# Hybrid decoder block, one core: another order for the first loads and products of the value projection

## The chip, the cores and the metric

One core of one Trainium2 chip. The metric is the device time of one execution in microseconds (us); the kernel before was run three times. Engines: PE (TensorE, matrix products), DVE (VectorE), ACT (ScalarE), POOL (GpSimd) and SP, which here only issues DMA loads. PEld is PE's loading of the stationary operand, which overlaps its products.

## The reference, cut to what matters

All arrays are f32. The block is a mixer (retention and RG-LRU heads), cross-attention into 256 memory tokens, and a gated convolutional FFN. The change touches the value projection of the memory, which the kernel computes first:

```
memn = rms_norm(mem, norm_mem_g[l])                 # mem: 256 x 2048
k = (memn @ wk).reshape(B, M, XA_HEADS, XA_HEAD_DIM)
v = (memn @ wv).reshape(B, M, XA_HEADS, XA_HEAD_DIM)  # wv: 2048 x 2048
```

The root-mean-square factor of a memory row is taken out of the product and multiplied in afterwards; only the gain `norm_mem_g` is multiplied in before it.

## The kernel before, in words

Every large product is made from two parts of each operand. A weight `w` becomes `whi`, a copy rounded to the format that PE multiplies in one pass, and `wlo = w - whi`; the activations become the same pair. A product is then three: hi by hi, hi by lo, lo by hi. All three go to the same place in PSUM.

**The stream of panels.** All weights lie in HBM as one stream of panels of 128x1024 (512 KB) in the order of use. SP loads them into four slots of `raw`. ACT makes `whi` of a panel (a copy, `split` at L527), DVE makes `wlo` (`split` at L877), and PE uses both. SP loads a slot anew once DVE has counted `lo_done` for it (L236 and L237); ACT overwrites a slot of `whi` once PE has counted `panels_used`. So PE, ACT, DVE and SP go round the four slots behind one another.

**The value projection** comes first (panels 0 to 31, `for n in range(16)` on PE). In a step PE uses two panels, which hold four tiles of 128 rows of K by 512 columns; for each tile and each half of the 256 tokens it makes three products of 128x512, so a step has 24 products (`wide`). `WIDE_ORDER` lists pairs (g, kp): columns g*512 and rows kp*512. The order of the first four steps is (0,0), (0,1), (0,2), (1,0), so the first three steps read 12 of the 16 tiles of the transposed memory.

**The transposed memory** lands in `kT` in six pieces (`MEM_PIECES`: tiles 0; 1; 2 and 3; 4 to 7; 8 to 11; 12 to 15). ACT multiplies a tile by its column of the gain and rounds it (`mem_hi`, L563), DVE computes the rest (`mem_lo`, L926). The gain is a column of `par`, which ACT loads at the very start (L555). PE waits for tiles with `mt_lo` in `first_use`.

**The first loads** are written out by hand. SP issues memory piece 0, the left half of panel 0, piece 1, the right half of panel 0, piece 2, panel 1, piece 3, panels 2 and 3, piece 4, and then the loop over the slots. ACT issues `par` at the start, piece 5 after the panels of step 0, and the rows of the memory (`vbuf`, `gel`, 1 MB each), which the mean squares need, after steps 1 and 2. POOL sets `ones` and at once loads `ident` and the positions. ACT and DVE work through the splits and the memory tiles in a fixed order of their own, the same as that of SP's loads.

**Afterwards** come the key projection and everything else; all of it is issued in program order on PE and takes its panels from the same stream.

Of the kernel before, what the change touches and what calls it, by code (L numbers as in the profile page):

```python
# [34 lines left out]
P = 128  # L35
# [78 lines left out]

def build(nc, stream, cols, xin, memin, xt_in, memt_in, pos, gates, decay, ident_in, gfin_in, out):
    with ExitStack() as ctx:
# [3 lines left out]
        def sem(name):  # L120
            return ctx.enter_context(nc.semaphore(name))
# [38 lines left out]
        gw = dmask[:, 0, :]  # L160
        xstage = scr[:, 0:2, :]
        row_mem = csr[:, 0, :]
        zout = vm
# [40 lines left out]
        def f32(ap):  # L204
            return ap.bitcast(F32)

        def two(bank):
            return bank.rearrange("p (a b) -> p a b", a=2)
# [5 lines left out]
        def _(sp):  # L214
# [16 lines left out]
            load_panel(3)  # L231
            load_mem(4)
            with sp.Fori(1, NC // 2) as m:
# [25 lines left out]
        def _(pe):  # L259
# [71 lines left out]
            def first_use(n, kt, s, k):  # L331

                pe.wait_ge(mt_lo, kt + 1)
                if n + s + k == 0:
                    pe.wait_ge(ktile_lo, 1)
                elif k == 0 or n + s == 0:
                    pe.wait_ge(lo_done, 2 * n + s + 1)

            for n in range(16):
                g, kp = WIDE_ORDER[n % 8]  # L340
                wide(n // 2, n % 2, mixT, range(4 * kp, 4 * kp + 4), 2 * g, kp == 0, kp == 3,
                     (lambda: vm_at(n)) if n in (7, 12) else None,
                     (lambda kt, s, k: first_use(n, kt, s, k)) if n in (0, 1, 2, 6) else None)

# [174 lines left out]
        def _(act):  # L519
# [38 lines left out]
            act.wait_ge(par_in, 16)  # L558

            def mem_hi(r):  # L560
                act.wait_ge(mem_in[r], 16)
                for f in range(*MEM_PIECES[r]):
                    A(mixT[:, f, 0, :], kT[:, f, :], ACT.Copy, scale=par[:, O_GM + f:O_GM + f + 1]).then_inc(mt_hi, 1)  # L563

            def first(s, c0=0):
                act.wait_ge(raw_landed[s], 16)
                A(whi[:, s, c0:], raw[:, s, c0:], ACT.Copy).then_inc(hi_done, 1)
# [12 lines left out]

# [12 lines left out]

            def load_last_mem():
                k0, k1 = MEM_PIECES[5]
                act.dma_start(kT[:, k0:k1, :], memt_in[:, k0:k1, :]).then_inc(mem_in[5], 16)

# [7 lines left out]
            def sines():  # L605
# [265 lines left out]
        def _(dve):  # L871
# [48 lines left out]

            dve.wait_ge(par_in, 16)

            def mem_lo(r):
                for f in range(*MEM_PIECES[r]):
                    dve.wait_ge(mt_hi, f + 1)
                    V.scalar_tensor_tensor(out=mixT[:, f, 1, :], in0=kT[:, f, :], scalar=par[:, O_GM + f:O_GM + f + 1],  # L926
                                           in1=f32(mixT[:, f, 0, :]), op0=ALU.mult, op1=ALU.subtract).then_inc(mt_lo, 1)

            def first(s, c0=0):
                dve.wait_ge(hi_done, s + 1)  # L930
                V.tensor_tensor(wlo[:, s, c0:], raw[:, s, c0:], f32(whi[:, s, c0:]), ALU.subtract).then_inc(lo_done, 1)  # L931

            mem_lo(0)
            dve.wait_ge(ktile_hi, 1)
            V.tensor_tensor(wlo[:, 0, :CG], raw[:, 0, :CG], f32(whi[:, 0, :CG]), ALU.subtract).then_inc(ktile_lo, 1)  # L935
            mem_lo(1)
            first(0, CG)
            mem_lo(2)
            first(1)
            mem_lo(3)  # L940
            first(2)
            first(3)

            def rms(n):
# [74 lines left out]
            side = {0: lambda: mem_lo(4), 2: lambda: mem_lo(5), (5, 2): lambda: rms(0), 7: lambda: read_row(0, row_mem),  # L1019
                    (2, 2): abs_lambda, (4, 2): log_sigmoid, (7, 2): log_sigmoid_end, (8, 2): angles,  # L1020
# [365 lines left out]


def decays():

# [20 lines left out]

def wide_stream(w, parts=(0, 1, 2, 3)):
    c = wide_chunks(w)
    return np.stack([c[parts[kp], 2 * i + g] for i in range(c.shape[1] // 2) for g, kp in WIDE_ORDER])

# [6 lines left out]
def weight_stream(a):  # L1421
# [11 lines left out]
    parts = [wide_stream(a["xa_wv"][0]), narrow_chunks(a["xa_wk"][0]), yu, wide_stream(v), heads,  # L1433
             wide_stream(a["w_out"][0], (2, 3, 0, 1)), narrow_chunks(a["xa_wq"][0]), wide_stream(a["xa_wo"][0])] + ffn
# [42 lines left out]
```

## Time and profile before

| | us |
|---|---|
| median of 3 runs | 1511.31 (1510.90 to 1511.93) |
| the profiled execution, its time | 1510.21 |
| the profiled execution, its span | 1508.4 |
| PE busy in the span | 1493.1 |
| DVE busy | 1076.9 |
| ACT busy | 818.1 |
| DMA | 288.88 MB, 192 GB/s on average |

The span goes from the first to the last instruction of the profiled execution; its time has 1.8 us more. All times below count from the start of the span. In the rows, `x3` is a count of instructions, and a name in brackets after `idle before` says what ended the idle time ahead of the instruction. A row of the timeline merges instructions of the same kind that follow one another: its first number is the start of the first, its second the time until the end of the last. Matrix products overlap, so the distance from one start to the next is the time that one costs, and not its own length.

### The profile page before, as it was taken

How to read it: one execution, taken by the hardware profiler on the slowest of the kernel's cores; microseconds unless marked ns; L12 is line 12 of the kernel's file. 1: busy time of each engine (PE TensorE's matmuls, PEld its weight loads, DVE VectorE, ACT ScalarE, POOL GpSimd, SP SyncE). 2: the span in 40 equal slices, each digit the busy share in tenths (PEclk: the TensorE clock that was granted, in tenths of full speed). 3: DMA queues.
4: the chain of work that ended last, by engine and by line, in shares of the span. 5: the costliest groups of instructions: out<-in, count | busy, mean ns of one | idle time of the engine just before them, and what ended most of it. 6: DMA issues, size and time to landing. Idle time of an engine off the chain costs nothing.

```text
span 1508.4 us, 24165 instructions
## 1 busy us (share of the span) xinstructions
PE 1493.1 (99%) x7908; PEld 1280.1 (85%) x7908; DVE 1076.9 (71%) x1576; ACT 818.1 (54%) x1184; POOL 2.9 (0%) x9
## 2 busy tenths in 40 slices
PE   8999999999999999999999999999999999999997
PEld 6888888888888888888888888888888888888886
DVE  5756676788887556665568777777777777777876
ACT  5644478745555546544566454454545555454654
POOL 0000000000000000000000000000000000000000
PEclk9999999999999999999999999999999999999999
DMA  8756655665557554445546655655555556555554
GB/s 307 271 193 219 208 177 190 201 201 167 176 167 240 179 187 160 155 149 195 187 164 199 190 194 187 192 185 194 192 185 195 184 190 195 193 183 191 185 194 139
DMA packets 80314, 288.88 MB, mean 192 GB/s; under 512 B 8928, under 2 KB 10464, under 8 KB 79376
## 3 DMA queue, kind: packets, MB, share of 16 engines
q1 hardware_dynamic: 76320, 276.33, 56.0%
q10 hardware_dynamic: 3456, 8.64, 1.7%
q0 software_dynamic: 496, 3.34, 0.6%
q8 instruction: 27, 0.44, 0.1%
q14 instruction: 15, 0.12, 0.0%
HBM read 286.18 MB, written 2.10 MB: 191 GB/s over the span
## 4 chain that ended last, share of the span: by engine, by line
PE 97%; DVE 1%; ACT 1%; DMA 0%; issue 0%; SPq 0%; ACTq 0%; DVEq 0%
PE ps L261 96%; PE ps L318 0%; DMA raw<-in_stream 0%; DVE wlo L877 0%; ACT whi L527 0%; DVE vm L1354 0%; DVE xres L1364 0%; PE ps L390 0%; ACT scr L761 0%; ACT scr L854 0%; DVE sm_ L1223 0%; DVE xres L1327 0%; SPq L217 0%; DVE wlo L931 0%; ACT vm L867 0%
## 5 line engine op out<-in xcount | busy, mean ns | idle before, releaser
L261 PE MATMUL ps<-xT,whi 128*128 128x512 f32 x2304 | 727.5, 397 | 0.2
L877 DVE TENSOR_TENSOR wlo<-raw,whi 128x1024 fp32r<-128x1024 f32 x516 | 623.3, 1222 | 129.5 <-ACT whi L527 120.0
L527 ACT ACTIVATE whi<-raw 128x1024 fp32r<-128x1024 f32 x516 | 531.7, 1050 | 227.5 <-PE ps L261 220.9
L261 PEld LDWEIGHTS ps<-xT,wlo 128*128 128x128 f32 x2304 | 432.8, 188 | 102.1
L261 PE MATMUL ps<-whi,mixT 128*128 128x512 f32 x1472 | 461.1, 391 | 7.2 <-DVE wlo L935 5.8
L261 PE MATMUL ps<-xT,wlo 128*128 128x256 f32 x2304 | 453.0, 278 | 0.0
L261 PEld LDWEIGHTS ps<-xT,whi 128*128 128x128 f32 x2304 | 352.6, 189 | 2.3 <-DVE wlo L877 0.8
L261 PEld LDWEIGHTS ps<-whi,mixT 128*128 128x128 f32 x1472 | 277.3, 188 | 65.6 <-DVE mixT L926 5.8
L261 PE MATMUL ps<-wlo,mixT 128*128 128x512 f32 x736 | 287.2, 390 | 0.0
L542 ACT ACTIVATE hl<-ps 128x256 f32<-128x256 f32 x160 | 61.1, 382 | 236.7 <-PE ps L261 236.6
L895 DVE TENSOR_TENSOR tmp<-ps,hl 128x256 f32<-128x256 f32 x160 | 67.8, 424 | 146.1 <-ACT hl L542 145.8
L261 PEld LDWEIGHTS ps<-wlo,mixT 128*128 128x128 f32 x736 | 138.8, 189 | 27.9
L1327 DVE TENSOR_TENSOR xres<-ps,xres 128x512 f32<-128x512 f32 x84 | 54.1, 686 | 60.5 <-PE ps L261 59.2
L1290 DVE SCALAR_TENSOR_TENSOR tmp<-tmp,par 128x255 f32<-128x255 f32 (+1 forms) x176 | 84.6, 481 | 11.1 <-DVE tmp L1290 1.5
L261 PE MATMUL ps<-mixT,whi 128*128 128x512 f32 x256 | 80.4, 395 | 0.0
L815 ACT ACTIVATE tmp<-tmp,par 128x256 f32<-128x256 f32 x88 | 53.0, 603 | 18.7 <-DVE tmp L1283 17.8
L261 PEld LDWEIGHTS ps<-mixT,wlo 128*128 128x128 f32 x256 | 48.1, 188 | 11.4
L824 ACT ACTIVATE mixT<-scr 128x256 fp32r<-128x256 f32 x44 | 18.4, 418 | 68.5 <-DVE scr L1300 39.1
L261 PE MATMUL ps<-mixT,wlo 128*128 128x256 f32 x256 | 50.3, 278 | 0.0
L261 PE MATMUL ps<-whi,xT 128*128 128x512 f32 x128 | 39.9, 391 | 0.0
L1283 DVE TENSOR_TENSOR tmp<-tmp,row 128x256 f32<-128x256 f32 x88 | 37.5, 426 | 3.0
L261 PEld LDWEIGHTS ps<-mixT,whi 128*128 128x128 f32 x256 | 39.1, 189 | 0.1
(173 smaller groups left out, 637.4 us busy)
## 6 DMA issues: line engine op xcount, KB each, us to landing
raw<-in_stream SPq DMA_DIRECT2D x519, 512.0 KB, 3.4
xres<-in_xin ACTq DMA_DIRECT2D x2, 1024.0 KB, 6.9
scr<-in_xt_in ACTq DMA_DIRECT2D x8, 256.0 KB, 3.6
xres<-in_xin POOLq DMA_DIRECT2D x1, 2048.0 KB, 12.0
out_x<-vm SPq DMA_DIRECT2D x4, 512.0 KB, 3.1
kT<-in_memt_in SPq DMA_DIRECT2D x2, 512.0 KB, 8.7
vbuf<-in_memin ACTq DMA_DIRECT2D x1, 1024.0 KB, 9.4
gel<-in_memin ACTq DMA_DIRECT2D x1, 1024.0 KB, 7.4
```

Source lines behind the costliest of these rows:

```text
L261: return nc.tensor.matmul(o, l, r, start=start, stop=stop, skip_group_check=True)
L527: A(whi[:, 2 * pr + s, :], raw[:, 2 * pr + s, :], ACT.Copy).then_inc(hi_done, 1)
L542: A(hl[:, pr, :], ps[:, 4 + pr, T:], ACT.Copy).then_inc(hl_copied, 1)
L815: A(tmp[:, 2 + ab, :], tmp[:, ab, :], ACT.Identity, scale=par[:, ds(4 * u + (O_FC + 2), 1)], bias=par[:, ds(4 * u + (O_FC + 3), 1)]).then_ ...
L824: A(mixT[:, k0 + k, 0, :], hold[:, k % 2, :], ACT.Copy).then_inc(hh_hi, 1)
L877: V.tensor_tensor(wlo[:, 2 * pr + s, :], raw[:, 2 * pr + s, :], f32(whi[:, 2 * pr + s, :]), ALU.subtract).then_inc(lo_done, 1)
L895: return V.tensor_tensor(dst, ps[:, 4 + pr, :T], hl[:, pr, :], ALU.add)
L1283: V.tensor_tensor(tmp[:, ab, :], tmp[:, 5, :], row[:], ALU.mult).then_inc(up_ready, 1)
L1290: ins = V.scalar_tensor_tensor(out=tmp[:, 2 + ab, sh:], in0=tmp[:, ab, :T - sh], scalar=par[:, ds(4 * u + (O_FC + tap), 1)], in1=tmp[:, 2 ...
L1327: V.tensor_tensor(x, ps[:, 2 * (n % 2) + tt, :], x, ALU.add).then_inc(fin_added, 1)
```

## The change

1. **The order of steps.** `VM_ORDER` takes the place of `WIDE_ORDER` for the value projection: (0,0), (1,0), (0,1), (1,1), (0,2), (1,2), (0,3), (1,3). The first two steps use the same four tiles of the memory, the next two the next four, and so on. The stream of panels is laid out accordingly. The number of products stays.
2. **The first two steps** (`opening(0)`, `opening(1)`). For each tile of K the six products come in another order: the four that need only `whi` first (activations hi, then lo), then the two with `wlo`. PE waits for `whi` alone, then for the low part of the memory tile, then for `wlo`.
3. **Loads.** The first tile of the memory and the gain come together from a new array (`first_in`, 128x272, 136 KB) into `hl`, by ACT's first load; `par` is ACT's second, and is waited for only after the opening. SP issues the left half of panel 0, piece 1, the right half of panel 0, piece 2, the two halves of panel 1, panels 2 and 3, piece 3. Pieces 4 and 5 are loaded by ACT, inside steps 0 and 1; their tiles are made in steps 2 and 4 (before: 0 and 2). POOL's two loads wait until panel 1 has landed.
4. **Products of ones.** As soon as `ones` is set, PE multiplies `ones` by `ones` nine times (`WARM`), into a bank that nothing reads before it is written again.

```diff
+VM_ORDER = ((0, 0), (1, 0), (0, 1), (1, 1), (0, 2), (1, 2), (0, 3), (1, 3))
+WARM = 9
...
+        first_mem = hl[:].rearrange("p a b -> p (a b)")[:, :KT + T]
...
-            load_mem(0)
-            sp.dma_start(raw[:, 0, :CG], stream[0, :, :CG]).then_inc(ktile_landed, 16)
-            load_mem(1)
-            sp.dma_start(raw[:, 0, CG:], stream[0, :, CG:]).then_inc(raw_landed[0], 16)
-            load_mem(2)
-            load_panel(1)
-            load_mem(3)
+            load_halves(0, lambda: load_mem(1))
+            load_mem(2)
+            load_halves(1)
             load_panel(2)
             load_panel(3)
-            load_mem(4)
+            load_mem(3)
...
+            pool.wait_ge(raw_landed[1], 16)
             pool.dma_start(ident[:], ident_in).then_inc(ident_in_s, 16)
...
+            def opening(g):
+
+                for kt in range(4):
+                    s, w = 2 * g + kt // 2, slice(kt % 2 * CG, (kt % 2 + 1) * CG)
+                    x_hi, x_lo = ([mixT[:, kt, j, tt * P:(tt + 1) * P] for tt in range(TT)] for j in range(2))
+                    if g == 0:
+                        pe.wait_ge(mt_hi, kt + 1)
+                    pe.wait_ge(half_hi if g + kt % 2 == 0 else hi_done, s + 1)
+                    for tt in range(TT):
+                        mm(ps[:, 2 * g + tt, :], x_hi[tt], whi[:, s, w], kt == 0, False)
+                    if g == 0:
+                        pe.wait_ge(mt_lo, kt + 1)
+                    for tt in range(TT):
+                        mm(ps[:, 2 * g + tt, :], x_lo[tt], whi[:, s, w], False, False)
+                    pe.wait_ge(half_lo if g + kt % 2 == 0 else lo_done, s + 1)
+                    for tt in range(TT):
+                        last = mm(ps[:, 2 * g + tt, :], x_hi[tt], wlo[:, s, w], False, False)
+                    if kt % 2:
+                        last.then_inc(panels_used, 1)
+
+            pe.wait_ge(ones_set, 1)
+            for i in range(WARM):
+                mm(bankA[:, :P], ones[:], ones[:], True, True)
+            opening(0)
+            opening(1)
+            for n in range(2, 16):
+                g, kp = VM_ORDER[n % 8]
...
+            act.dma_start(first_mem, first_in).then_inc(mem_in[0], 16)
             act.dma_start(par[:, :O_FC], cols[:, :O_FC]).then_inc(par_in, 16)
...
             mem_hi(0)
-            act.wait_ge(ktile_landed, 16)
-            A(whi[:, 0, :CG], raw[:, 0, :CG], ACT.Copy).then_inc(ktile_hi, 1)
+            first_half(0, 0)
             mem_hi(1)
-            first(0, CG)
+            first_half(0, 1)
             mem_hi(2)
-            first(1)
-            mem_hi(3)
+            first_half(1, 0)
+            first_half(1, 1)
             first(2)
             first(3)
+            mem_hi(3)
+            act.wait_ge(par_in, 16)
...
-            side = {0: lambda: mem_hi(4), (0, 2): load_last_mem, 2: lambda: mem_hi(5), 3: lam_exp, (8, 2): load_taps,
-                    12: sines}
+            side = {0: lambda: load_mem(4), 1: lambda: load_mem(5), 2: lambda: mem_hi(4), 3: lam_exp,
+                    4: lambda: mem_hi(5), (8, 2): load_taps, 12: sines}
```

DVE's order changes like ACT's (`mem_lo` for `mem_hi`, the low part of a half or panel for its high part).

PE at its very start. `mixT` holds the memory tiles (hi and lo), `ps` is PSUM; the names after `waits` are semaphores. Before:

```order
L261 MATMUL ps<-whi,mixT 128x512 [waits ktile_lo,mt_lo]
L261 MATMUL ps<-wlo,mixT 128x512
L261 MATMUL ps<-whi,mixT 128x512 x2
L261 MATMUL ps<-wlo,mixT 128x512
L261 MATMUL ps<-whi,mixT 128x512
L261 MATMUL ps<-whi,mixT 128x512 [waits lo_done,mt_lo]
```

And now:

```order
L271 MATMUL ps<-ones 128x128 [waits ones_set]
L271 MATMUL ps<-ones 128x128 x8
L271 MATMUL ps<-whi,mixT 128x512 [waits half_hi,mt_hi]
L271 MATMUL ps<-whi,mixT 128x512
L271 MATMUL ps<-whi,mixT 128x512 [waits mt_lo]
L271 MATMUL ps<-whi,mixT 128x512
L271 MATMUL ps<-wlo,mixT 128x512 [waits half_lo]
L271 MATMUL ps<-wlo,mixT 128x512
L271 MATMUL ps<-whi,mixT 128x512 [waits hi_done,mt_hi]
```

The nine products of ones stand ahead, and the first four products of a tile no longer wait for a low part of the weights.

ACT from its first memory tile to the first split of the loop (`kT` and, now, `hl` hold memory tiles as they landed). Before:

```order
L563 ACTIVATE mixT<-kT,par 128x256 [waits mem_in0,par_in,chain_a]
L571 ACTIVATE whi<-raw 128x512 [waits ktile_landed]
L563 ACTIVATE mixT<-kT,par 128x256 [waits mem_in1]
L567 ACTIVATE whi<-raw 128x512 [waits raw_landed0]
L563 ACTIVATE mixT<-kT,par 128x256 [waits mem_in2]
L563 ACTIVATE mixT<-kT,par 128x256
L567 ACTIVATE whi<-raw 128x1024 [waits raw_landed1]
L563 ACTIVATE mixT<-kT,par 128x256 [waits mem_in3]
L563 ACTIVATE mixT<-kT,par 128x256 x3
L567 ACTIVATE whi<-raw 128x1024 [waits raw_landed2]
L567 ACTIVATE whi<-raw 128x1024 [waits raw_landed3]
L527 ACTIVATE whi<-raw 128x1024 [waits panels_used,raw_landed0]
```

And now:

```order
L596 ACTIVATE mixT<-hl 128x256 [waits mem_in0,chain_a]
L601 ACTIVATE whi<-raw 128x512 [waits half_landed0]
L596 ACTIVATE mixT<-kT,hl 128x256 [waits mem_in1]
L601 ACTIVATE whi<-raw 128x512 [waits raw_landed0]
L596 ACTIVATE mixT<-kT,hl 128x256 [waits mem_in2]
L596 ACTIVATE mixT<-kT,hl 128x256
L601 ACTIVATE whi<-raw 128x512 [waits half_landed1]
L601 ACTIVATE whi<-raw 128x512 [waits raw_landed1]
L605 ACTIVATE whi<-raw 128x1024 [waits raw_landed2]
L605 ACTIVATE whi<-raw 128x1024 [waits raw_landed3]
L596 ACTIVATE mixT<-kT,hl 128x256 [waits mem_in3]
L596 ACTIVATE mixT<-kT,hl 128x256 x3
```

Panel 1 is made in two halves, and the four tiles of piece 3 moved behind panels 2 and 3; panel 4 (slot 0 again) is next in both.

SP's loads, before:

```order
L217 DMA kT<-in_memt_in 128x256
L224 DMA raw<-in_stream 128x512
L217 DMA kT<-in_memt_in 128x256
L226 DMA raw<-in_stream 128x512
L217 DMA kT<-in_memt_in 128x512
L220 DMA raw<-in_stream 128x1024
L217 DMA kT<-in_memt_in 128x1024
L220 DMA raw<-in_stream 128x1024 x2
L217 DMA kT<-in_memt_in 128x1024
```

And now:

```order
L231 DMA raw<-in_stream 128x512
L224 DMA kT<-in_memt_in 128x256
L234 DMA raw<-in_stream 128x512
L224 DMA kT<-in_memt_in 128x512
L231 DMA raw<-in_stream 128x512
L234 DMA raw<-in_stream 128x512
L227 DMA raw<-in_stream 128x1024 x2
L224 DMA kT<-in_memt_in 128x1024
```

The first tile went to ACT's queue, one piece of 512 KB left the list, and the other one is now behind panels 2 and 3.

## Rows read from the trace of the kernel before

**Rows 1.** The page: span, busy time, and the chain that ended last.

```profile
span 1508.4 us, 24165 instructions
...
PE 1493.1 (99%) x7908; PEld 1280.1 (85%) x7908; DVE 1076.9 (71%) x1576; ACT 818.1 (54%) x1184; POOL 2.9 (0%) x9
...
PE 97%; DVE 1%; ACT 1%; DMA 0%; issue 0%; SPq 0%; ACTq 0%; DVEq 0%
```

**Rows 2.** Waits of PE over the whole span: total us, times, longest us.

```profile
PE ps L261 <- DVE wlo L935: 5.8, 1, 5.8
PE ps L261 <- DVE wlo L931: 1.3, 1, 1.3
```

**Rows 3.** Timeline of PE: start us, us, instruction.

```profile
5.83 0.76 PE L261 MATMUL ps<-whi,mixT 128*128 128x512 f32 x1 [5.83 <-DVE wlo L935]
...
10.65 0.43 PE L261 MATMUL ps<-wlo,mixT 128*128 128x512 f32 x1
10.92 0.40 PE L261 MATMUL ps<-whi,mixT 128*128 128x512 f32 x1
12.57 0.47 PE L261 MATMUL ps<-whi,mixT 128*128 128x512 f32 x1 [1.25 <-DVE wlo L931]
...
20.73 0.62 PE L261 MATMUL ps<-whi,mixT 128*128 128x512 f32 x2
...
50.88 0.60 PE L261 MATMUL ps<-tmp,ones 128*128 128x128 f32 x4
51.24 0.48 PE L261 MATMUL ps<-whi,mixT 128*128 128x512 f32 x1
```

**Rows 4.** Windows: stretch us, busy PE, PEld, DVE, ACT, POOL (x), PEclk, DMA share, GB/s.

```profile
5.80:10.90 5.10, 4.99 (x11) 3.53 (x12) 2.06 (x4) 2.84 (x5) 0.00 (x0) 1.00 0.97 345
12.57:20.73 8.16, 8.16 (x36) 6.57 (x36) 6.82 (x12) 6.04 (x10) 0.00 (x0) 1.00 0.89 334
```

**Rows 5.** Timeline of ACT.

```profile
3.83 0.51 ACT L563 ACTIVATE mixT<-kT,par 128x256 fp32r<-128x256 f32 x1 [1.13 <-DMA par<-in_cols]
4.33 0.63 ACT L571 ACTIVATE whi<-raw 128x512 fp32r<-128x512 f32 x1
6.12 0.51 ACT L563 ACTIVATE mixT<-kT,par 128x256 fp32r<-128x256 f32 x1 [1.16 <-DMA kT<-in_memt_in]
7.30 0.63 ACT L567 ACTIVATE whi<-raw 128x512 fp32r<-128x512 f32 x1 [0.68 <-DMA raw<-in_stream]
8.82 0.91 ACT L563 ACTIVATE mixT<-kT,par 128x256 fp32r<-128x256 f32 x2 [0.89 <-DMA kT<-in_memt_in]
10.10 1.06 ACT L567 ACTIVATE whi<-raw 128x1024 fp32r<-128x1024 f32 x1 [0.37 <-DMA raw<-in_stream]
11.37 1.71 ACT L563 ACTIVATE mixT<-kT,par 128x256 fp32r<-128x256 f32 x4 [0.20 <-DMA kT<-in_memt_in]
12.98 2.02 ACT L567 ACTIVATE whi<-raw 128x1024 fp32r<-128x1024 f32 x2
16.54 1.06 ACT L527 ACTIVATE whi<-raw 128x1024 fp32r<-128x1024 f32 x1 [1.55 <-DMA raw<-in_stream]
...
31.16 1.06 ACT L527 ACTIVATE whi<-raw 128x1024 fp32r<-128x1024 f32 x1 [1.90 <-DMA raw<-in_stream]
```

**Rows 6.** Timeline of DVE.

```profile
11.19 1.23 DVE L931 TENSOR_TENSOR wlo<-raw,whi 128x1024 fp32r<-128x1024 f32 x1 [0.94 <-ACT whi L567]
...
17.70 1.23 DVE L877 TENSOR_TENSOR wlo<-raw,whi 128x1024 fp32r<-128x1024 f32 x1 [1.29 <-ACT whi L527]
...
32.25 1.23 DVE L877 TENSOR_TENSOR wlo<-raw,whi 128x1024 fp32r<-128x1024 f32 x1 [1.69 <-ACT whi L527]
```

**Rows 7.** DMA traffic in 3:8 us (first row) and 9.3:15.3 us (second row).

```profile
DMA packets 764, 1.44 MB, mean 288 GB/s; under 512 B 111, under 2 KB 277, under 8 KB 764
...
DMA packets 687, 2.49 MB, mean 415 GB/s; under 512 B 79, under 2 KB 79, under 8 KB 687
```

**Rows 8.** Timeline of SP and POOL at the start.

```profile
0.75 0.40 SPq L217 DMA_DIRECT2D kT<-in_memt_in  x1
1.20 0.43 SPq L224 DMA_DIRECT2D raw<-in_stream  x1
...
0.74 0.20 POOL L248 MEMSET ones<- 128x128 f32 x1 [0.29 <-POOLq L1470]
```

More of the change, by code:

```diff
@@ L112, in leave, with build @@
         self.n, self.reg, self.per = 0, 0, 0
-def build(nc, stream, cols, xin, memin, xt_in, memt_in, pos, gates, decay, ident_in, gfin_in, out):
+def build(nc, stream, cols, xin, memin, xt_in, memt_in, first_in, pos, gates, decay, ident_in, gfin_in, out):
     with ExitStack() as ctx:
@@ L172, in build @@
         hl_copied = sem("hl_copied")
-        ktile_landed, ktile_hi, ktile_lo = sem("ktile_landed"), sem("ktile_hi"), sem("ktile_lo")
+        half_landed = [sem(f"half_landed{i}") for i in range(2)]
+        half_hi, half_lo = sem("half_hi"), sem("half_lo")
         par_in, ident_in_s, pos_in, mask_in, fpar_in = (sem(n) for n in ("par_in", "id_in", "pos_in", "mask_in", "fpar_in"))
@@ L205, in f32, with mem_tile @@
             return ap.bitcast(F32)
+        def mem_tile(f):
+            return kT[:, f, :] if f else first_mem[:, KT:]
         def two(bank):
@@ L562, in mem_hi, with first_half, first @@
                 for f in range(*MEM_PIECES[r]):
-                    A(mixT[:, f, 0, :], kT[:, f, :], ACT.Copy, scale=par[:, O_GM + f:O_GM + f + 1]).then_inc(mt_hi, 1)
-            def first(s, c0=0):
+                    A(mixT[:, f, 0, :], mem_tile(f), ACT.Copy, scale=first_mem[:, f:f + 1]).then_inc(mt_hi, 1)
+            def first_half(s, half):
+                act.wait_ge((half_landed, raw_landed)[half][s], 16)
+                w = slice(half * CG, (half + 1) * CG)
+                A(whi[:, s, w], raw[:, s, w], ACT.Copy).then_inc((half_hi, hi_done)[half], 1)
+            def first(s):
                 act.wait_ge(raw_landed[s], 16)
-                A(whi[:, s, c0:], raw[:, s, c0:], ACT.Copy).then_inc(hi_done, 1)
+                A(whi[:, s, :], raw[:, s, :], ACT.Copy).then_inc(hi_done, 1)
             mem_hi(0)
-            act.wait_ge(ktile_landed, 16)
-            A(whi[:, 0, :CG], raw[:, 0, :CG], ACT.Copy).then_inc(ktile_hi, 1)
+            first_half(0, 0)
             mem_hi(1)
-            first(0, CG)
+            first_half(0, 1)
             mem_hi(2)
-            first(1)
-            mem_hi(3)
+            first_half(1, 0)
+            first_half(1, 1)
             first(2)
             first(3)
+            mem_hi(3)
+            act.wait_ge(par_in, 16)
             def row_squares(rows, tt, landed):
@@ L925, in mem_lo, with first_half, first @@
                     dve.wait_ge(mt_hi, f + 1)
-                    V.scalar_tensor_tensor(out=mixT[:, f, 1, :], in0=kT[:, f, :], scalar=par[:, O_GM + f:O_GM + f + 1],
+                    V.scalar_tensor_tensor(out=mixT[:, f, 1, :], in0=mem_tile(f), scalar=first_mem[:, f:f + 1],
                                            in1=f32(mixT[:, f, 0, :]), op0=ALU.mult, op1=ALU.subtract).then_inc(mt_lo, 1)
-            def first(s, c0=0):
+            def first_half(s, half):
+                dve.wait_ge((half_hi, hi_done)[half], s + 1)
+                w = slice(half * CG, (half + 1) * CG)
+                ins = V.tensor_tensor(wlo[:, s, w], raw[:, s, w], f32(whi[:, s, w]), ALU.subtract)
+                ins.then_inc((half_lo, lo_done)[half], 1)
+            def first(s):
                 dve.wait_ge(hi_done, s + 1)
-                V.tensor_tensor(wlo[:, s, c0:], raw[:, s, c0:], f32(whi[:, s, c0:]), ALU.subtract).then_inc(lo_done, 1)
+                V.tensor_tensor(wlo[:, s, :], raw[:, s, :], f32(whi[:, s, :]), ALU.subtract).then_inc(lo_done, 1)
             mem_lo(0)
-            dve.wait_ge(ktile_hi, 1)
-            V.tensor_tensor(wlo[:, 0, :CG], raw[:, 0, :CG], f32(whi[:, 0, :CG]), ALU.subtract).then_inc(ktile_lo, 1)
+            first_half(0, 0)
             mem_lo(1)
-            first(0, CG)
+            first_half(0, 1)
             mem_lo(2)
-            first(1)
-            mem_lo(3)
+            first_half(1, 0)
+            first_half(1, 1)
             first(2)
             first(3)
+            mem_lo(3)
+            dve.wait_ge(par_in, 16)
             def rms(n):
@@ L1017, in vm_out @@
                                     None, ALU.mult)
-            side = {0: lambda: mem_lo(4), 2: lambda: mem_lo(5), (5, 2): lambda: rms(0), 7: lambda: read_row(0, row_mem),
+            side = {2: lambda: mem_lo(4), 4: lambda: mem_lo(5), (5, 2): lambda: rms(0), 7: lambda: read_row(0, row_mem),
                     (2, 2): abs_lambda, (4, 2): log_sigmoid, (7, 2): log_sigmoid_end, (8, 2): angles,
@@ L1385, in two_pi_parts, with first_tile @@
     return parts + [float(np.float32(rest))]
+def first_tile(gain, memt):
+    return np.ascontiguousarray(np.concatenate([gain.reshape(KT, P).T, memt[:, 0, :]], 1))
 def decays():
@@ L1408, in wide_chunks, with wide_stream @@
     return w.reshape(k // 512, 4, P, n // CG, CG).transpose(0, 3, 2, 1, 4).reshape(k // 512, n // CG, P, 4 * CG)
-def wide_stream(w, parts=(0, 1, 2, 3)):
+def wide_stream(w, parts=(0, 1, 2, 3), order=WIDE_ORDER):
     c = wide_chunks(w)
-    return np.stack([c[parts[kp], 2 * i + g] for i in range(c.shape[1] // 2) for g, kp in WIDE_ORDER])
+    return np.stack([c[parts[kp], 2 * i + g] for i in range(c.shape[1] // 2) for g, kp in order])
 def transposed(x):
```

24 lines of the change are left out of this document (12 added, 12 removed).

## The prediction
> **What bounds the kernel now.** The page comes first: PE is busy for 1493.1 of 1508.4 us, and the chain that ended last is PE for 97% [rows 1]. The list of PE's waits says where the rest is: over the whole span PE waits twice, 5.8 us ahead of its first product and 1.3 us ahead of its 13th [rows 2]. After 12.57 us it never waits again. So the change can gain only in the first 13 us, and lose wherever a wait appears later.
>
> PE's timeline [rows 3] gives the prices. From 12.57 to 20.73 us there are 36 products in 8.16 us without a pause [rows 4]: 0.2267 us each, PE's higher clock. From 5.83 to 10.92 us only 11 follow one another in 5.1 us [rows 4], pauses included; two in a row there start 0.43 us apart, which is the lower clock (1.2 GHz against 2.4). The rows from 10.65 to 10.92 already lie 0.27 us apart: the clock rose about 4.9 us after PE began. The column PEclk reads 1.00 over this stretch too, so I read the clock from the distances.
>
> I count in one quantity: **when PE starts its 49th product of 128x512**, the first of step 2. Before it is at 20.73 us (product 13 at 12.57 plus 36 x 0.2267). From there both kernels have the same number of products left, so this moment's shift is the gain, unless a new wait appears.
>
> ACT's timeline shows why PE started late: ACT waits for a landing in front of nearly every piece until 11.37 us, and again at 16.54 us [rows 5]. The opening is bound by the DMA, in the order in which the loads are issued. From 3 to 8 us it moves 288 GB/s, from 9.3 to 15.3 us 415 GB/s [rows 7]. A load of 512 KB (524 kB in the units of GB/s) costs 1.82 us at the first rate and 1.26 at the second; the pieces at 10.10 and 11.37 us [rows 5] are 1.27 apart, which fits. I call a load ready when ACT can start on it.
>
> **The change, part by part.**
>
> *The first product.* Before: ready 3.83, a tile 0.50, a half panel 0.63 (ACT), its low part (DVE), PE at 5.83. Now PE needs only the high part. The first load has 136 KB instead of 68.5, up to 0.24 us more at 288 GB/s, so ACT starts at 3.8 to 4.3, say 4.1; tile and half end at 5.25 and PE begins near 5.3, 0.5 us earlier. The half panel's place in front saves SP 0.45 us of issue time [rows 8]. The Trainium skill ("DMA: Bandwidth & Descriptors", section on issuing engines not being separate DMA queues) says that loads from SP, ACT and GpSimd share the same 16 DMA engines, and that issuing from another one saves only sequencer time. By that rule the move to ACT's queue makes no bytes come sooner, so the first half lands hardly before it did; counting SP's and ACT's queues as separate would put PE's first product 0.4 us earlier, and would not change the sum, which a later load decides.
>
> *Products of ones.* `ones` is set at 0.94 us [rows 8]. Two such products cost 0.36 us at the high clock (50.88 to 51.24 [rows 3]), so nine cost 9 x 0.36 = 3.2 us at the low one: PE is busy from 1.0 to 4.3. If they count, the clock rises 4.9 us after 1.0, at 5.9, and not after 5.3. They cost nothing, since PE has nothing else to do; if they ran past 5.3 they would delay it.
>
> *The opening, tile by tile.* Each K tile is six products, 1.36 us at the high clock. Tiles 0 and 1 follow their halves of panel 0 (before ready at 7.30; now without POOL's 192 KB ahead, which cost 0.5 at 415 and 0.68 at 288 GB/s, about 6.6) and end near 8.5. Piece 2 was ready at 8.82, now 8.1; with 0.91 for its two tiles and 0.63 for the half panel, tile 2 starts at 9.7 and tile 3 ends at 12.4. PE has waited some 1.2 us by then.
>
> *Bound A, panel 2.* Before it would be ready at 11.37 + 1.27 = 12.64. Piece 3 (1.26) and POOL's loads (0.5 to 0.68) no longer lie ahead; panel 1 in halves may cost up to 1.82 - 1.26 = 0.56 more. So 10.7 to 11.4, high part done by 12.0 to 12.4. Step 1 starts at 12.4 with four products (0.91) that need no low part; that is there at 13.4 (0.10 + 1.23 on DVE [rows 6], 0.14 to PE), which costs 0.1. Step 1 takes 24 x 0.2267 = 5.44 and ends at 17.9 (17.4 to 18.3).
>
> *Bound B, panel 4.* PE needs its low part for step 2. It was ready at 16.54. Only piece 4 has left the list ahead of it (POOL's loads are delayed until panel 1 has landed, near 9 us, and still pass before it): 1.24 to 1.79 us less, plus 0 to 0.56 for the halves. So 14.75 to 15.9. I take 15.3, near the lower price of a load (1.24), since at this place the stream runs at the fast rate and what is gone is one such load. Piece 3 now comes just before, at 14.0, and its four tiles take ACT 1.61 (11.37 to 12.98). Then the split of panel 4: 1.16 to DVE's start (16.54 to 17.70), 1.23 on DVE, 0.14 to PE. Sum 14.0 + 1.61 + 1.16 + 1.23 + 0.14 = **18.2 us** (17.6 to 18.8 over the ends). ACT's queue has room: panel 3's high part is done by 13.5.
>
> B ends last, with A close behind. Step 2 starts at 18.2 and not 20.73: **2.5 us gained** (1.9 to 3.1 from B alone).
>
> *After that.* Panel 5 follows 1.3 us after panel 4, and PE needs it 2.72 us later. Pieces 4 and 5, now issued by ACT near 16.5 and 19.3, are made in steps 2 and 4, in each case one step of 5.44 us ahead of their use as before; their four tiles (1.6 us on either engine) fit beside two splits (2.1 on ACT, 2.5 on DVE). `ident`, the positions and `par` come later, but ahead of their uses at 49 us and beyond. Cost nothing each, as long as the landings hold.
>
> The span then is 1508.4 - 2.5 = 1505.9, the profiled time 1507.7. The median of the runs lies 1.1 above the profiled execution's time, and shifts alike: 1511.3 - 2.5 = **1508.8 us**.
>
> **The rivals.**
>
> 1. *The products of ones do nothing* (they end a microsecond before the real ones, and the clock starts its count anew). For it: no row shows such a gap at the low clock before. Against: the shorter pauses at the low clock, and 1.25 us at the high one [rows 3], did no harm. Then tiles 0 and 1 take 12 x 0.43 from 5.3 to 10.4, tiles 2 and 3 to 13.2, step 1 to 18.6: 2.1 gained, 1509.2. The skill's "TensorE: Matmul & The Clock Gate" (Part 1) says that the moment of the rise shifts from run to run; that would move only tiles 0 and 1.
> 2. *The DMA gains more than bytes.* POOL's loads lay in the slow stretch; if they made it slow, all loads from piece 1 on come 0.5 to 1.0 us earlier than I have them. A and B both move to 17.2 to 17.6: 3.1 to 3.6 gained, 1508.0.
> 3. *A bulk load holds up a panel: slower.* Between 16 and 21 us ACT now issues piece 4, piece 5 and 1 MB of memory rows, where before there was one piece less. Before, panel 9 was ready only at 31.16 after a wait of 1.90 [rows 5]; its low part ended at 33.48 [rows 6], and PE needed it 60 products after 20.73, at 34.33. The slack was 0.85 us. If both pieces (1.05 MB, 3.6 us at 288 GB/s) pass ahead of one panel in addition to the rows, it comes 3.6 later and PE stalls 2.8, which already turns the gain into a loss of 0.3; anything of the rows beyond that adds to it. With 3.5 of stall: 1512.3. Against it: the panels concerned are issued before the rows this time.
> 4. *The change shows nothing*: the wait only moves from product 13 to panel 4, worse than B's late end (ready at 16.5 as before, since the stream is bound by something other than bytes). Then 15.2 + 4.14 = 19.4: 1.3 gained, 1510.0.
>
> **How the numbers follow.** A measurement of this kernel can tell about 0.2%, 3.0 us, from no change, so the forecast itself counts as the same. Forecast case: 0.68 (a third of it beyond 3.0 us gained, with the noise of a median of few runs). Rival 1: 0.10. Rival 2: 0.12, mostly beyond. Rival 3: 0.05, of which 0.03 beyond +0.2% and the rest on either side of no change. Rival 4: 0.05. Faster: 0.22 + 0.11 = 0.33; slower: 0.04; same: 0.63. The range reaches from rival 2 (1507.4, with its early end 3.6 and the noise) to just past rival 4 (1510.4); it leaves out rival 3 and the tails.
>
> **What the changed profile would show.** PE's 49th product of 128x512 at 18.2 us, with a wait of a few tenths for a low part of L916 just before it (B), and waits of about a microsecond in all between tiles 1 and 3 of the opening. First product near 5.3; distances of 0.43 us only until about 5.9. ACT starting on panel 4 behind the tiles of piece 3, near 15.6. The key projection beginning 2.5 us earlier than before. The prediction is wrong if PE waits anywhere after step 2; if the distances stay at 0.43 until 10 us, rival 1 holds; if ACT starts on panel 2 before 10.5, rival 2; if it starts on panel 4 after 16.5, rival 4.

## The result

| | before | changed |
|---|---|---|
| median, us | 1510.9 (1509.62 to 1511.93, 7 runs) | 1505.77 (1505.65 to 1506.23, 7 runs) |
| profiled execution: time, span | 1510.21, 1508.4 | 1505.75, 1504.0 |

The ratio of the times is 0.9966 (95% interval 0.9956 to 0.9977): 5.1 us less, where 2.5 was forecast. The two profiled executions lie 4.5 us apart. The measured time is 1.6 us below the low end of the range that was given.

PE's waits in the changed kernel, over the whole span (total us, times, longest):

```profile
PE ps L271 <- POOL ones L257: 1.0, 1, 1.0
PE ps L271 <- ACT whi L601: 0.2, 1, 0.2
```

The two waits of [rows 2] are gone. What is left lies ahead of the first real product. PE's timeline of the changed kernel (`x18` are the nine products of ones: each leaves two records in the trace, where a product of the rounded parts leaves one):

```profile
1.00 4.21 PE L271 MATMUL ps<-ones 128*128 128x128 f32 x18 [1.00 <-POOL ones L257]
5.37 1.20 PE L271 MATMUL ps<-whi,mixT 128*128 128x512 f32 x4 [0.16 <-ACT whi L601]
6.41 0.63 PE L271 MATMUL ps<-wlo,mixT 128*128 128x512 f32 x2
6.88 1.07 PE L271 MATMUL ps<-whi,mixT 128*128 128x512 f32 x4
...
10.96 1.07 PE L271 MATMUL ps<-whi,mixT 128*128 128x512 f32 x4
...
16.45 0.40 PE L271 MATMUL ps<-whi,mixT 128*128 128x512 f32 x1
```

Read it by starts. The first tile's six products take 6.88 - 5.37 = 1.51 us, against 1.36 at the high clock: the clock is up from the second product on. The 49th product starts at 16.45 us (20.73 before [rows 3], forecast 18.2): 48 products in 11.08 us, 0.231 each, with no pause. The shift of 4.28 us is kept to the end (4.4 in the span).

ACT's timeline of the changed kernel shows where the loads were, beside [rows 5]:

```profile
4.20 0.51 ACT L596 ACTIVATE mixT<-hl 128x256 fp32r<-128x256 f32 x1 [1.01 <-DMA hl<-in_first_in]
...
6.37 0.91 ACT L596 ACTIVATE mixT<-kT,hl 128x256 fp32r<-128x256 f32 x2 [0.22 <-DMA kT<-in_memt_in]
...
9.40 1.06 ACT L605 ACTIVATE whi<-raw 128x1024 fp32r<-128x1024 f32 x1 [0.63 <-DMA raw<-in_stream]
...
13.79 1.06 ACT L560 ACTIVATE whi<-raw 128x1024 fp32r<-128x1024 f32 x1
...
27.57 1.06 ACT L560 ACTIVATE whi<-raw 128x1024 fp32r<-128x1024 f32 x1 [2.81 <-DMA raw<-in_stream]
```

And DVE's:

```profile
28.66 1.23 DVE L916 TENSOR_TENSOR wlo<-raw,whi 128x1024 fp32r<-128x1024 f32 x1 [2.59 <-ACT whi L560]
```

Memory piece 2 is ready at 6.37 (8.82 before, forecast 8.1), panel 2 at 9.40 (forecast 10.7 to 11.4), and panel 4's split starts at 13.79 (16.54 before, forecast 15.6). In the stretch from 3 to 8 us the DMA now moves 339 GB/s, and not the 288 of [rows 7]:

```profile
DMA packets 1055, 1.70 MB, mean 339 GB/s; under 512 B 127, under 2 KB 434, under 8 KB 1055
```

The last row of ACT is a warning: panel 9 was ready only at 27.57. Its low part ends at 28.66 + 1.23 = 29.89, and PE needs it 60 products after 16.45, at 30.05. The slack that was 0.85 us is down to 0.16.

### The profile page after: what moved, and what is told of

Its sections match the earlier page's. It is cut to its first block, busy times and chain, and to the rows that moved or that the text cites. A ratio compares the mean times of both kernels' runs of the same rounds, so it can differ in the third digit from the quotient of the medians.

```text
span 1504.0 us, 24205 instructions
## 1 busy us (share of the span) xinstructions
PE 1494.7 (99%) x7926; PEld 1282.6 (85%) x7926; DVE 1076.4 (72%) x1577; ACT 818.5 (54%) x1185; POOL 2.9 (0%) x9
## 4 chain that ended last, share of the span: by engine, by line
PE 97%; DVE 1%; ACT 1%; issue 0%; DMA 0%; ACTq 0%; DVEq 0%
PE ps L271 97%; PE ps L328 0%; DVE wlo L916 0%; ACT whi L560 0%; DVE vm L1399 0%; DMA hl<-in_first_in 0%; DVE xres L1409 0%; PE ps L423 0%; ACT scr L800 0%; ACT scr L893 0%; DVE sm_ L1268 0%; DVE xres L1372 0%; ACT vm L906 0%; PE ps L477 0%; DVE tmp L934 0%
## 5 line engine op out<-in xcount | busy, mean ns | idle before, releaser
L271 PEld LDWEIGHTS ps<-mixT,wlo 128*128 128x128 f32 x256 | 48.1, 188 | 11.4
```

Of the source, the lines that this page charges most:

```text
L271: return nc.tensor.matmul(o, l, r, start=start, stop=stop, skip_group_check=True)
```

## The experiments

All times are medians beside the kernel before on the same chip (1510.6 to 1510.9 there). The changed kernel's own 1505.77 was measured in another series; its seven runs lie within 0.6 us. I name two moments for each: "panel 2" (ACT starts its split; 9.40 in the changed kernel) and "49th" (PE starts its 49th product of 128x512; 16.45).

### POOL's loads, alone

**e1**: the changed kernel without POOL's wait.

```diff
-            pool.wait_ge(raw_landed[1], 16)
```

> The changed kernel, but POOL issues its two loads (ident and the positions, 192 KB) at once, as before the change. Theory A (these loads hold up the early stream by more than their bytes): ACT starts the split of panel 2 at 10.7 us or later (9.40 in the changed kernel), PE waits in the opening, its 49th product of 128x512 starts at 17.7 or later (16.45), and the time is 1507.0 or more. Theory B (only bytes count, and the stream was faster for another reason, such as halves of panel 1 or the tile on ACT's queue): panel 2 is 0.5 to 0.7 later, 9.9 to 10.1, the 49th product starts at 16.6 to 16.9, and the time is 1506.0 to 1506.3.

1506.76 us. Panel 2 at 10.27 (0.87 later), the 49th at 17.43. The forecasts of both theories missed: it is more than bytes and less than theory A. **e4** puts the same wait into the kernel before.

> The kernel before, with one edit: POOL's two loads wait until panel 1 has landed. Theory A (they hold up the early stream by more than their bytes): ACT starts panel 1 at 9.1 or earlier (10.10 before), PE's 13th product starts 1.0 us or more earlier (11.6 or less, 12.57 before); 1.0 to 1.5 us gained. Theory B (bytes only): panel 1 at 9.4 to 9.6, 13th product at 11.9 to 12.1, 0.5 to 0.7 gained.

1510.40 against 1510.82: no difference that the runs can tell (ratio 0.9987 to 1.0006). The profile is clearer: panel 1 at 9.18 (10.10), the 13th product at 11.65 (12.57), 0.92 us earlier both. That too lies between theory A and theory B. So POOL's 192 KB cost 0.9 us in this stretch, where I had priced 0.5 to 0.68.

### Products of ones

**e2** leaves them out, **e10** makes five.

```diff
-            for i in range(WARM):
-                mm(bankA[:, :P], ones[:], ones[:], True, True)
```

> The changed kernel without the nine products of ones. Theory A (they bring the rise of the clock forward, and every early tile is on the path now): the first tiles run at the lower clock for about 4.5 us from 5.4, some 10 products cost 0.43 instead of 0.23, and the 49th product starts 2 us later, at 18.5; 1507.8. Theory B (they do nothing, the clock would rise at the same time anyway, or the loads have slack that takes up the loss): 49th product at 16.5 to 17.0, within 0.5 us of the changed kernel.

1507.70. PE's timeline of e2:

```profile
5.37 2.04 PE L271 MATMUL ps<-whi,mixT 128*128 128x512 f32 x4 [5.37 <-ACT whi L599]
7.21 1.05 PE L271 MATMUL ps<-wlo,mixT 128*128 128x512 f32 x2
8.07 1.91 PE L271 MATMUL ps<-whi,mixT 128*128 128x512 f32 x4
9.77 0.80 PE L271 MATMUL ps<-wlo,mixT 128*128 128x512 f32 x2
10.41 1.09 PE L271 MATMUL ps<-whi,mixT 128*128 128x512 f32 x4
...
18.59 0.39 PE L271 MATMUL ps<-whi,mixT 128*128 128x512 f32 x1
```

The first two tiles take 5.04 us instead of 2.86 (5.37 to 8.23), and all of it reaches the 49th, which starts 2.14 later (the medians lie 1.9 apart). Theory A held. With five products:

> The changed kernel with five products of ones instead of nine; they end near 3.1 us and PE pauses until 5.4. Theory A (the products must last until the real ones or nearly so): the clock is still low at the first tile, up to ten products at 0.43; the 49th product of 128x512 between 17.5 and 18.6 (16.45 with nine, 18.59 without), near 1507. Theory B (it is enough that PE began early): the clock rises at about 5.5 as with nine; 16.5, 1505.8.

1507.85. PE pauses for 1.95 us between the fifth and the first real product; the first tile takes 2.70 us (5.45 to 8.15), the 49th starts at 17.88. It is not enough to begin early. This execution took 1507.15 us, 0.7 less than the median of e10, and the medians of e10 and e2 (1507.85 and 1507.70) show no gain from five products at all.

**e9** puts the nine products into the kernel before, alone.

> The kernel before with the nine products of ones ahead and nothing else. In e8 a pause of 2.0 us before PE's 13th product was followed by distances of 0.43 us (the clock had fallen), while the pause of 1.25 us in the kernel before was not. Theory A (the loads bind the first 13 us of the kernel before, so a faster start only lengthens PE's pause before the 13th product): the first twelve products are done by 9.3 at the latest, the pause is 2.5 us or longer, the 13th product still starts at 12.4 to 12.7, and the clock may fall after it: between 0 and 2 us slower than before, no gain. Theory B (the ones are a gain by themselves): 13th product earlier, or the later products faster, 0.5 us or more gained.

1510.75, no difference (0.9988 to 1.0007). PE's timeline of e9 shows why:

```profile
6.06 0.47 PE L261 MATMUL ps<-whi,mixT 128*128 128x512 f32 x1 [0.85 <-DVE wlo L938]
...
9.46 0.40 PE L261 MATMUL ps<-whi,mixT 128*128 128x512 f32 x1
12.43 0.50 PE L261 MATMUL ps<-whi,mixT 128*128 128x512 f32 x1 [2.57 <-DVE wlo L934]
12.73 0.62 PE L261 MATMUL ps<-wlo,mixT 128*128 128x512 f32 x1
13.15 1.05 PE L261 MATMUL ps<-whi,mixT 128*128 128x512 f32 x2
14.01 0.63 PE L261 MATMUL ps<-wlo,mixT 128*128 128x512 f32 x1
...
15.71 0.82 PE L261 MATMUL ps<-whi,mixT 128*128 128x512 f32 x2
16.38 0.40 PE L261 MATMUL ps<-wlo,mixT 128*128 128x512 f32 x1
```

The twelve products are done by 9.9 us (theory A had said 9.3), the loads are nearly where they were (ACT starts panel 1 at 9.96, before at 10.10), and PE waits 2.57 us. Then the distances are 0.43 again until about 16: the clock has fallen.

### Upper halves first

**e3** gives each tile of the opening its old waits and order (all parts first, then hi hi, hi lo, lo hi).

> The changed kernel, but each tile of the opening waits for all of its parts and makes its products in the old order (hi hi, hi lo, lo hi for each half of the tokens). Theory A (the upper halves first are worth the low part's time once, for the first tile, since PE is the bound from there on): first product at 6.0 instead of 5.4, 49th product 0.6 to 0.7 later, 17.1; 1506.4. Theory B (every tile waits for its own low part): a wait at tiles 3 and at panel 2 too (low part of panel 2 at 11.8), 49th product at 17.4 or later, 1506.8 or more.

1506.73. First product at 6.00 (5.37), 49th near 17.26 (16.45). The list of PE's waits has one for a low part, of 0.95 us, ahead of the first product, and none for the 48 products behind it. That is what theory A says of the waits: the reordering is worth the low part of the first half panel, once. Its size, 0.6 to 0.9 us, lies between the two forecasts (49th at 17.1 or 17.4, 1506.4 or 1506.8): 0.63 is the first product, and the other 0.2 to the 49th is not explained.

### The order of steps, alone

**e8**: the kernel before with `VM_ORDER` and its loads of memory pieces.

```diff
-                g, kp = WIDE_ORDER[n % 8]
+                g, kp = VM_ORDER[n % 8]
...
             load_panel(1)
-            load_mem(3)
             load_panel(2)
             load_panel(3)
-            load_mem(4)
+            load_mem(3)
```

> The kernel before with the new order of steps alone: VM_ORDER, memory piece 3 loaded and made behind panels 2 and 3, pieces 4 and 5 loaded by ACT in steps 0 and 1 and made in steps 2 and 4. No products of ones, POOL's loads at once, products in the old order. PE's wait for panel 1 (13th product) is not touched by it, and panels 2 and 3 were no bound before. Theory A (the order has no gain of its own, it only takes piece 3 from in front of panel 2, which the faster opening needs): 13th product at 12.4 to 12.7, 49th at 20.6 to 20.8, within 0.3 us of the kernel before. Theory B (it is the order that gains): 0.8 us or more gained.

1510.53 against 1510.63: nothing. The order makes room in the stream that the old opening cannot use. In its profiled execution (1511.76 us) PE's pause before the 13th product was longer than usual:

```profile
12.68 0.71 PE L261 MATMUL ps<-whi,mixT 128*128 128x512 f32 x1 [2.01 <-DVE wlo L931]
13.19 0.63 PE L261 MATMUL ps<-wlo,mixT 128*128 128x512 f32 x1
13.62 1.05 PE L261 MATMUL ps<-whi,mixT 128*128 128x512 f32 x2
```

Here too the clock fell after it.

### Why the loads came so early

Four edits on which load goes where, each with the bytes nearly unchanged.

**e5**: the changed kernel, the first tile on SP's queue.

```diff
-            act.dma_start(first_mem, first_in).then_inc(mem_in[0], 16)
...
+            sp.dma_start(first_mem, first_in).then_inc(mem_in[0], 16)
             load_halves(0, lambda: load_mem(1))
```

> The changed kernel, but the first tile of the memory is SP's first load again and not ACT's; bytes and everything behind it stay the same. Theory C (in the first 6 us SP's queue delivers one load of 128 rows in 0.8 to 1.0 us whatever its length, so that a small load costs the stream its place and not its bytes, unless it is on the other queue): every later load of SP comes 0.7 to 0.9 later; ACT starts panel 2 at 10.1 to 10.3 (9.40 in the changed kernel), the 49th product of 128x512 starts at 17.2 or later (16.45), and the time is 1506.5 to 1506.8. Theory B (bytes only): the sum of bytes is unchanged, panel 2 stays at 9.3 to 9.6, and only the first product may move, by 0.4 or less.

1507.12. The first product starts earlier (4.80) but panel 2 comes at 10.90, 1.5 us late, and the 49th at 18.13. SP's issuing is not what holds the loads up: SP had issued everything up to the right half of panel 1 by 4.00 us, and the right half of panel 0, issued by 2.57, was ready only at 7.64. PE's timeline of e5:

```profile
4.80 1.16 PE L272 MATMUL ps<-whi,mixT 128*128 128x512 f32 x4
5.81 0.63 PE L272 MATMUL ps<-wlo,mixT 128*128 128x512 f32 x2
8.41 1.17 PE L272 MATMUL ps<-whi,mixT 128*128 128x512 f32 x4 [1.97 <-ACT whi L601]
9.41 0.63 PE L272 MATMUL ps<-wlo,mixT 128*128 128x512 f32 x2
```

**e7** is the mirror image in the kernel before, with POOL's loads late as in e4.

> The kernel before with POOL's two loads late (as in e4) and, besides, memory piece 0 loaded by ACT (second, behind the parameters) and no longer by SP. Theory C: all of SP's loads from piece 1 on come 0.7 to 0.9 earlier than in e4: panel 1 starts on ACT at 8.3 to 8.5 (9.18 in e4), PE's 13th product of 128x512 at 10.8 to 11.2 (11.65), if PE has then done the first twelve. Theory B: panel 1 stays at 9.1, the 13th product at 11.6.

1509.36 (ratio 0.9989, 0.9979 to 0.9998). Panel 1 at 8.56, 0.62 before e4's (theory C had asked for 0.7 to 0.9). The 13th product did not come sooner than about 12, because the first one was late (7.10). Up to here theory C held in its direction.

**e6**: panel 1 as one load.

> The changed kernel, but SP loads panel 1 as one load of 512 KB, and both of its halves are made after that has landed. Theory C: the stream is by then at its full rate, panel 2 comes at 9.3 to 9.5 as in the changed kernel, panel 1 is ready when its right half was, 8.1, so tile 2 starts at 8.8 (8.23) and the 49th product at 17.0. Theory D (rows of 4 KB behind the small loads slow these down, as in the kernel before, where panel 1 was such a load): memory piece 2 is ready only at 7.2 or later (6.37) and panel 2 at 10.2 or later; the 49th product at 17.5 or later, 1506.9.

1506.75. Panel 2 at 9.48: the halves cost the stream nothing (I had allowed up to 0.56). With the whole panel, tile 2 starts 0.75 us later (8.98 instead of 8.23, with a wait of 0.60) and the 49th 0.8 later (17.24). Theory D fell as to panel 2; memory piece 2, though, was ready at 6.92, 0.55 later than in the changed kernel, so what lies behind a small load did move it.

**e11**: memory piece 1 on ACT's queue too.

> The changed kernel, but memory piece 1 (one tile) is loaded by ACT between its first load and the parameters, and no longer by SP. Theory C (a small load on SP's queue costs the stream its place, not its bytes): SP's right half of panel 0 and everything behind it come 0.5 to 1.0 earlier, panel 2 on ACT at 8.4 to 8.9 (9.40); PE is bound by its own products from the first on, so the time stays at 1505.8. Theory B (bytes only; what the other edits showed came from something else): panel 2 stays at 9.3 to 9.5, and the time too.

1506.88. Panel 2 at 10.31, 0.9 later where theory C asked for 0.5 to 1.0 earlier. Theory C fell: it is not the place in SP's queue alone. So did theory B: the bytes are the same, and panel 2 was to stay at 9.3 to 9.5. The windows from 4 to 7 us of four kernels (stretch, us, busy PE, PEld, DVE, ACT, POOL, PEclk, DMA share, GB/s); first the changed kernel, then the one before, e5, and e11:

```profile
4.00:7.00 3.00, 2.84 (x13) 2.31 (x13) 2.23 (x5) 2.58 (x6) 0.00 (x0) 1.00 0.97 342
```

```profile
4.00:7.00 3.00, 1.18 (x3) 1.02 (x4) 1.52 (x3) 1.46 (x3) 0.00 (x0) 1.00 0.89 264
```

```profile
4.00:7.00 3.00, 2.44 (x12) 1.66 (x11) 1.53 (x3) 1.14 (x2) 0.00 (x0) 1.00 0.64 187
```

```profile
4.00:7.00 3.00, 2.58 (x10) 2.07 (x10) 1.96 (x4) 1.95 (x4) 0.00 (x0) 1.00 0.96 280
```

In e5 the DMA engines stand idle for a third of this stretch, in e11 they are busy but slower. The memory pieces are read with rows 16 KB apart in HBM, the panels' rows lie together (4 KB apart). **e13** and **e14** read the pieces from copies of their own.

```diff
-                sp.dma_start(kT[:, k0:k1, :], memt_in[:, k0:k1, :]).then_inc(mem_in[r], 16)
+                src = {1: mp1, 2: mp2, 3: mp3}.get(r)
+                sp.dma_start(kT[:, k0:k1, :], memt_in[:, k0:k1, :] if src is None else src).then_inc(mem_in[r], 16)
```

> e5 (first tile on SP's queue) with memory pieces 1 to 3 read from copies of their own, so that their 128 rows lie one behind the other in HBM and not 16 KB apart. Theory E (rows 16 KB apart are what makes the stretch from 4 to 7 us slow): panel 2 back to 9.3 to 9.8 (10.90 in e5), DMA above 300 GB/s in 4 to 7 us (150 to 236 in e5); 49th product of 128x512 at 16.6 to 17.0. Theory F (which load is on which queue decides, wherever the rows lie): panel 2 at 10.6 or later, as in e5.

1506.84, panel 2 at 10.53: a quarter of e5's loss came back. The windows of e13:

```profile
4.00:7.00 3.00, 2.31 (x12) 1.72 (x11) 1.46 (x3) 1.60 (x3) 0.00 (x0) 1.00 0.91 323
3.00:8.00 5.00, 4.12 (x21) 3.43 (x20) 2.58 (x5) 3.23 (x7) 0.00 (x0) 1.00 0.85 273
```

From 4 to 7 us the DMA has the rate that theory E asked for, over 300 GB/s, but from 3 to 8 us it moves 273, where the changed kernel moves 339. Neither theory gave the time of panel 2.

> The kernel before with memory pieces 0 to 4 read from copies of their own (rows one behind the other in HBM). Theory E: panel 1 on ACT at 9.4 or earlier (10.10), PE's 13th product at 11.9 or earlier, 0.7 to 1.5 us gained. Theory F: panel 1 at 9.9 to 10.2, nothing gained.

1509.61 against 1510.71 (ratio 0.9990, 0.9981 to 1.0000): 1.1 us less, at the edge of what the runs can tell, with panel 1 at 8.99 instead of 10.10 and the 13th product at 11.46 instead of 12.57. The Trainium skill's "DMA: Bandwidth & Descriptors" (Latency and other measured facts) reports, for copies of tiles with rows of 16 KiB, 207 GB/s at a row pitch of 512 KiB and 164 at 2 MiB; the runs here show a loss at a pitch of 16 KB, in this opening. The copies also lie at other addresses than `memt_in`, and no run separates that from the pitch.

**e15** and **e16** move the parameters' load behind panel 3, in e5 and in the changed kernel.

> e5 with ACT's load of the parameters (68.5 KB) behind panel 3, so that SP's queue is the only one with loads in the first 8 us. Theory F1 (two queues beside one another slow each other): the stream is faster than in e5 by more than 0.2 us of bytes, panel 2 at 10.2 or earlier. Theory F2 (SP's queue alone cannot keep the DMA busy when its first loads are small): panel 2 stays at 10.6 to 11.1.

> The changed kernel with the load of the parameters behind panel 3. Bytes: 68.5 KB less ahead, so panel 2 at 9.2 (9.40) and the left half of panel 0 up to 0.2 earlier; the first product at 5.2 to 5.4 and the time 1505.6 to 1505.8. If ACT's second load is what keeps the early stream fast (the opposite, as in F2): panel 2 at 10 or later, 1506.5.

1509.65 and 1509.02. Panel 2 comes at 10.37 (10.90 in e5), between what F1 and F2 said, and at 9.60 (9.40 in the changed kernel, 9.2 expected), so the second load on ACT's queue is not what kept the stream fast. The times are worse for another reason that my edit brought in, and the time expected for e16 (1505.6 to 1505.8) missed by over 3 us: ACT waits for `par` ahead of panel 4, and it landed over 4 us after its issue.

```profile
15.55 1.06 ACT L560 ACTIVATE whi<-raw 128x1024 fp32r<-128x1024 f32 x1 [1.71 <-DMA par<-in_cols]
```

This is e16; panel 4 was split 1.76 us later than in the changed kernel, and PE waited 1.1 us for its low part. A second wait, of 1.2 us, came at 30.50: panel 8 was ready only at 27.66 (22.10 in the changed kernel), while memory pieces 4 and 5 and the rows of the memory were being loaded. That is the kind of wait that rival 3 described; that these loads held the panel up is likely but not shown.

### A version meant to be faster

**e12**: DVE makes the high part of the first half panel, while ACT makes the first tile; eight products of ones.

> A version meant to be faster than the changed kernel: DVE makes the high part of the very first half panel while ACT makes the first memory tile, and eight products of ones. Theory A (the opening is now PE alone, bound by its first product): first product at 4.85 to 5.0 (5.37), the 49th 0.2 to 0.5 earlier, 16.0 to 16.25, 1505.3 to 1505.6. Theory B (the loads have no slack left, or the clock has not risen at 4.9): tiles 0 to 3 wait or run at 0.43 by as much as was gained; 1505.7 to 1506.3.

1505.70 (1505.61 to 1506.07), the same as the changed kernel. PE's timeline:

```profile
4.75 1.90 PE L271 MATMUL ps<-whi,mixT 128*128 128x512 f32 x4
6.49 0.62 PE L271 MATMUL ps<-wlo,mixT 128*128 128x512 f32 x2
```

The first product starts 0.62 us earlier and runs at the low clock: the first four take 1.74 us instead of 1.04, and the fifth starts at 6.49, where it was 6.41. So in this execution the clock rose only near 6.4 us, about 0.9 later than in the changed kernel's, and that took the gain.

The moment of the rise differs between profiled executions, though PE begins the products of ones at 1.00 us in all of them. In e5 and e6 the nine take 3.80 and 3.77 us instead of 4.21, so the high clock was there before they ended (by 4.8 us). In the changed kernel it came near 5.5. In e1, e11 and e16 the first four real products take 1.33 to 1.49 us instead of 1.04, so it came at about 6 or later. The prediction had said that this moment shifts. Why e12's median gains nothing either is not shown: one execution has a profile, and by estimate an early rise as in e5 would have let it keep its 0.6 us (the first product starts that much earlier). No version was faster than the changed kernel.

## Why the prediction was wrong

The direction was right, the bound and the size were not.

- **What bounds the kernel before**: confirmed by e9 and e8. A faster start or another order of steps alone gained nothing, since the loads decided.
- **First product**: forecast 5.3, measured 5.37.
- **Products of ones**: counted, as forecast. One costs 0.42 us at the low clock, not 0.36, which I had doubled from a distance at the high clock in [rows 3]. They end at 5.21, and the clock is up near 5.5 us, with the second real product (forecast 5.9); in other executions it is up between 4.8 and 6.4 us, so the 4.9 us of one trace were too little to go by. Their worth, 2.1 us (e2), is larger than the forecast allowed, since I had the loads as the bound behind them.
- **The failed step is the price of the early loads.** Bound A was to end the opening at 17.9 and bound B at 18.2; neither was reached. I wrote "panel 2 at 10.7 to 11.4"; it was 9.40. Of the 1.3 to 2.0 us, 0.2 to 0.4 is POOL's loads (0.9 and not 0.5 to 0.68: e1, e4), and up to 0.56 the halves of panel 1, which cost nothing (e6). The rest is 1.1 at either end (10.7 - 9.4 - 0.2, or 11.4 - 9.4 - 0.4 - 0.56). I had put at nothing the order of the small loads and the queue that each is on, and these move later loads by 0.6 to 1.5 us: 0.6 in e7, 1.5 in e5, 0.9 in e11. No run gives their share of the 1.1 alone. Rows 16 KB apart cost 1.1 in e14 and 0.4 in e13, but the changed kernel still reads all pieces but the first tile that way, so how much of them is in the 1.1 is open. I had reasoned that moving the first tile to ACT's queue brings no bytes forward, from the Trainium skill's rule in "DMA: Bandwidth & Descriptors" (section on issuing engines) that all queues share the same 16 DMA engines and another one saves only sequencer time. The measurement differs: with the first tile on SP's queue (e5) they move 187 GB/s from 4 to 7 us, with it on ACT's 342. So neither my rate of 288 nor a sum of bytes can price a load there.
- **Bound B** followed A's error: panel 4 was split at 13.79, behind piece 3 as forecast, 1.8 us early. (Its sum adds up to 18.14, not 18.2, and the 1.24 to 1.79 for a load stand for the 1.26 to 1.82 worked out before; neither matters.) With both gone, the opening is bound by PE from the first product on, and the microsecond of waits forecast between tiles 1 and 3 is not there.
- **Rival 2** ("the DMA gains more than bytes") had the right effect, and its sign appeared (panel 2 before 10.5), but its size was too small (3.1 to 3.6 us; it was 4.3 to the 49th product), and its cause, POOL's loads, holds for 0.2 to 0.4 us only. The other rivals did not occur. Rival 3 came near: panel 9's slack is 0.16 us.
- **From the profile to the median.** A second term failed. I had added 1.1 us, the distance of the median from the profiled execution before, and said that it shifts alike. In the changed kernel it is 0.02 (1505.77 and 1505.75). So the miss of 3.0 us (1508.8 forecast) is 1.9 of the opening and 1.1 of this term; and of the 5.1 us between the medians, 0.6 is not in the profiles. The kernel before varies by 3.9 us between runs (1509.6 to 1513.5 over all series), the changed one by 0.6. In e8 and e9 a pause of 2.0 and 2.6 us ahead of the 13th product was followed by seven or eight products at the low clock, 1.6 us more. That runs of the kernel before with a longer pause than its profile's 1.25 do the same is argued; the record supports it in part. In the four series beside the experiments, 35 of its 109 runs took 1511.4 us or more. All nine with a mean granted clock of 0.997 are among these, but 21 of the 22 above 1512.1 us read 0.998, so they may have another reason.
- **Chances**: 0.33 for faster by over 0.2% was too low; the range rested on bounds A and B alone, which share the error of one rate.

What stays open is why the small loads go faster in one order than in another. Bytes, a place in SP's queue, rows of 4 KB behind them, and the parameters' load were each tried and fell as the sole cause; reading the memory pieces from copies whose rows lie together gained in both kernels where it was tried (e13, e14), but e13 got only a quarter of the loss back.

## What to carry to other kernels

In the first microseconds, a list of loads is not priced by its bytes at an average rate: try two or three orders and queues, and take loads that nobody needs soon out of the way (0.9 us for 192 KB here). Parts of an opening change can be worth nothing alone and 2 us together: the products of ones gained nothing while loads were the bound, and 2.1 us once PE was. Warm-up products must reach almost to the first real one: a gap of 0.16 to 0.60 us was harmless (changed kernel, e6), one of 1.95 was not (e10). A start made earlier than the clock's rise gains little, and the rise is not at the same time in every execution.

## What the runs showed of the hardware that I had not expected

- The granted clock in the rows reads 1.00 in these stretches in all kernels; only the distances of products (0.43 and 0.23 us) show the two levels.
- PE's pauses of 0.3 to 1.97 us at the high clock left it high (0.32 in e1, 1.25 in the kernel before, 1.97 in e5); pauses of 2.01 and 2.57 us (e8, e9) were followed by the low clock, for 3.5 us.
- After the same nine products from 1.00 us on, the high clock came before 4.8 us in e5 and e6 and at about 6 or later in e1, e11 and e16.
- Reading tiles from their own contiguous copies, the same bytes in the same order, brought panel 1 forward by 1.1 us in a 10 us opening (e14).
